# A hybrid decoder step: x loaded first, the embedding norm's scale and bias at the transposes' readout, state loads ahead of a weight load, sample tokens finished between V blocks

**Profile.** The page is one execution under the profiler, slowest core; times in us unless marked ns, Lnnn a source line. Parts: engine busy times, 40 slices in busy tenths (PEclk is TensorE's granted clock), DMA queues, the critical chain, the costliest instruction groups (busy, mean ns, idle before and its releaser), DMA issues.

```text
span 1113.0 us, 21176 instructions
## 1 busy us (share of the span) xinstructions
PE 1055.7 (95%) x6858; PEld 922.4 (83%) x6858; DVE 847.4 (76%) x1970; ACT 545.3 (49%) x1103; POOL 593.7 (53%) x557
## 2 busy tenths in 40 slices
PE   3999978979999999899999999999999999999993
PEld 3785675539989999899999999998888888888882
DVE  5926874353999999579999999836777777777777
ACT  2142131114567877655545444455555555555552
POOL 3992473016669999799999999781101011010101
PEclk9999997999999999899999999999999999999997
DMA  8340414435345555466666666558877777777751
GB/s 296 99 153 1 152 61 114 128 112 172 134 133 179 187 183 189 148 219 216 210 208 217 208 209 211 178 188 299 304 259 227 246 242 243 246 230 248 230 199 43
DMA packets 73646, 209.28 MB, mean 188 GB/s; under 512 B 11056, under 2 KB 20400, under 8 KB 73472
## 3 DMA queue, kind: packets, MB, share of 16 engines
q1 hardware_dynamic: 64384, 175.20, 46.5%
q0 software_dynamic: 9216, 33.56, 10.8%
HBM read 202.23 MB, written 4.73 MB: 186 GB/s over the span
## 4 chain that ended last, share of the span: by engine, by line
PE 86%; POOL 4%; DVE 3%; issue 3%; DMA 2%; SPq 1%; ACT 0%; POOLq 0%; ACTq 0%; DVEq 0%
PE bank L870 31%; PE bank L790 31%; PE bank L853 5%; PE bank L574 5%; POOL parts L1677 3%; PE bank L584 3%; PE bank L773 2%; PE bank L592 1%; PE bank L652 1%; PE bank L809 1%; PE bank L749 1%; PE bank L740 1%; DVE small L1123 1%; PE bank L633 1%; PE bank L671 1%
## 5 line engine op out<-in xcount | busy, mean ns | idle before, releaser
L905 ACT ACTIVATE parts<-raw 128x512 fp32r<-128x512 f32 x544 | 342.7, 632 | 349.3 <-PE bank L790 204.1
L1677 POOL TENSOR_TENSOR parts<-raw,parts 128x512 fp32r<-128x512 f32 x292 | 383.7, 1333 | 114.6 <-ACT parts L905 110.0
L790 PE MATMUL bank<-xw,parts 128*128 128x256 f32 (+1 forms) x3456 | 437.2, 287 | 6.5 <-POOL parts L1677 4.4
L790 PEld LDWEIGHTS bank<-xw,parts 128*128 128x128 f32 x3456 | 423.9, 191 | 7.9 <-POOL parts L1677 4.8
L870 PE MATMUL bank<-parts,w_hi 128*128 128x512 f32 x1024 | 315.4, 390 | 0.0
L1533 DVE TENSOR_TENSOR parts<-raw,parts 128x512 fp32r<-128x512 f32 x252 | 171.7, 692 | 95.5 <-ACT parts L905 94.6
L870 PEld LDWEIGHTS bank<-parts,w_hi 128*128 128x128 f32 x1024 | 192.2, 188 | 39.9 <-issue 0.4
L870 PE MATMUL bank<-parts,w_lo 128*128 128x512 f32 x512 | 199.4, 390 | 0.0
L1712 POOL DMA_INDIRECT v_got<-in_blocks,row_u x32 | 35.8, 1119 | 271.4 <-DVE acc_s L1562 263.6
L870 PEld LDWEIGHTS bank<-parts,w_lo 128*128 128x128 f32 x512 | 96.2, 188 | 20.0
L1491 DVE TENSOR_SCALAR hot_g<-bank,idx_t 128x128 f32<-128x128 f32 x256 | 102.7, 401 | 0.0
(11 more groups left out here) (305 smaller groups left out, 1038.4 us busy)
## 6 DMA issues: line engine op xcount, KB each, us to landing
raw<-in_blocks SPq DMA_DIRECT2D x272, 512.0 KB, 3.4
w_ring<-in_w_in SPq DMA_DIRECT2D x5, 2048.0 KB, 8.1
w_ring<-in_w_out SPq DMA_DIRECT2D x2, 2048.0 KB, 8.0
s_samp<-in_state SPq DMA_DIRECT2D x8, 256.0 KB, 6.1
rows_ln<-in_rows SPq DMA_DIRECT2D x4, 512.0 KB, 6.1
out_hg_sample<-s_samp SPq DMA_DIRECT2D x8, 256.0 KB, 4.6
rows_emb<-in_rows SPq DMA_DIRECT2D x2, 512.0 KB, 5.9
wglu<-in_w_glu SPq DMA_DIRECT2D x1, 1024.0 KB, 5.3
```

The costliest lines, as they stand in the source:

```text
L790: last = mm(b[:, 0:cols], w[:, a, :], xw[:, x, c, 0:cols], start=(c == 0 and (a, x) == (0, 0)), stop=(c == DC - 1 and a == 1))
L905: A(parts[:, q % 4, 0, :], raw[:, s % 4, (q % 2) * 512:(q % 2 + 1) * 512], ACT.Copy).then_inc(hi_ready, 1)
L1677: G.tensor_tensor(parts[:, q % 4, 1, :], raw[:, q // 2 % 4, (q % 2) * 512:(q % 2 + 1) * 512], parts[:, q % 4, 0, :].bitcast(F32), ALU.subt ...
```

**Starting point.**

| what | value |
|---|---|
| time, median of 3 runs | 1115.08 us (1114.35 to 1115.21) |
| profiled execution: its time, its span | 1114.75 us, 1113.0 us |
| TensorE (PE) busy | 1055.7 us, 95% of the span |
| VectorE (DVE), GpSimd (POOL), ScalarE (ACT) busy | 847.4, 593.7, 545.3 us |
| TensorE's waits for the first transpose, for `x_tok` after it | 14.2 us, 7.1 us |
| TensorE's wait for `s_samp` (the samples' state) | 3.1 us |
| last V product ends, last store is issued | 1094.4 us, 1110.0 us |
| granted TensorE clock from 165 to 181, 181 to 192, 192 to 203 us | 0.89, 0.64, 0.74 |
| granted TensorE clock from 20 to 151 and from 203 to 240 us | 1.00 |

**Computes.**

```python
xp = _layer_norm(jnp.concatenate([meta, x_prompt], axis=1), ln_emb_g, ln_emb_b)
xs = _layer_norm(x_sample, ln_emb_g, ln_emb_b)
# layer, for prompt (xp) and sample tokens (xs):
proj = x @ w_in + b_in                       # q, f, v, gate, u
o, s_hg_new = _hgrn2_chunked(q, k, v, logf, s_hg)   # s_hg: matrix state of the samples
o_hg = rms(o) * hg_norm_g * silu(gate)
y, s_re_new, s_im_new = _s5_scan(u, ...)
z = gelu(y); o_ssm = z * sigmoid(z @ w_glu + b_glu)
mix = concatenate([o_hg, o_ssm]) @ w_out
x = _layer_norm(DN_ALPHA * x + mix, ln1_g, ln1_b)
# expert layer: 8 heads choose 16 of 16384 experts for each token
e, g = chosen experts and their softmax weights
a = gelu(einsum('thkd,td->thk', u_tab[e], x))
ffn = einsum('thk,thkd->td', g * a, v_tab[e])
x = _layer_norm(DN_ALPHA * x + ffn, ln2_g, ln2_b)
```

**Change tried.**

- Start: ahead of the first weight load only the x tiles remain on the sync queue, the constants go on ScalarE's queue, and `rows_emb` moves to another place and is loaded about 150 us later. VectorE only standardizes (x minus mean, times 1/std, in one pass), with the next tile's statistics between; scale and bias are applied in channel layout, where they are one number for each partition, as the transposes are read (ScalarE and VectorE). The residual needs them in token layout too, so two passes over each tile are added ahead of the first layer norm's sum.
- Middle: the eight `s_samp` loads go ahead of the seventh weight load and of `w_glu`. The gate products go from GpSimd, between its levels, to VectorE, after `S` 1; ScalarE's wait for them falls away.
- End: the sample rows are added after every third V block instead of every fourth. The sample tokens' sum over heads runs on TensorE after V block 103, and their layer norm and store between the V blocks that follow. The last two V blocks are computed for token tile 0 and then for tile 1; residual and statistics go by halves of 512 columns, and tile 1's last pass stays on VectorE, in two halves with a store each.

```diff
@@ sync
-            for i in range(2):
-                sp.dma_start(rows_emb[:, i, :], rows_in[i, :].partition_broadcast(P)).then_inc(rows_sem, 16)
             sp.dma_start(x_tok[:, 1, :], x_prompt[112:240, :]).then_inc(x_in[1], 16)
...
             load_w(0)
+            sp.dma_start(cols[:, :], cols_in).then_inc(cols_sem, 16)
+            sp.dma_start(s5raw[:, :, :, :].rearrange("p a b c -> p (a b c)"), s5bc).then_inc(cols_sem, 16)
+            load_w(1)
             sp.dma_start(mask_words[:, :], masks_in).then_inc(masks_sem, 16)
-            load_w(1)
...
-            for n in range(3, 7):
+            for n in range(3, 6):
                 load_w(n)
-            sp.wait_ge(gate_done, 3)
-            sp.dma_start(wglu[:, :, :], w_glu.rearrange("(c p) e -> p c e", p=P)).then_inc(wglu_sem, 16)
             sp.wait_ge(hin_ready, 1)
             for b in range(NB):
                 sp.dma_start(s_samp[:, b, :, :], state[b].rearrange("h k v -> k h v")).then_inc(s0_sem, 16)
+            load_w(6)
+            sp.wait_ge(k_decayed, tiles_before(P) + 3)
+            sp.wait_ge(q_decayed, tiles_before(P) + 1)
+            for i in range(2):
+                sp.dma_start(rows_emb[:, i, :], rows_in[i, :].partition_broadcast(P)).then_inc(rows_sem, 16)
...
+            sp.wait_ge(gate_done, 3)
+            sp.dma_start(wglu[:, :, :], w_glu.rearrange("(c p) e -> p c e", p=P)).then_inc(wglu_sem, 16)
...
+            sp.wait_ge(y_sample_ready, 1)
+            sp.dma_start(y_sample, x_s[0:NG, :]).then_inc(out_sem, 16)
             sp.wait_ge(y_out_ready, 1)
             sp.dma_start(y_prompt[0:P, :], x_res[:, 0, :]).then_inc(out_sem, 16)
-            sp.wait_ge(y_out_ready, 2)
-            sp.dma_start(y_prompt[P:SEQ, :], x_res[:, 1, :]).then_inc(out_sem, 16)
-            sp.wait_ge(y_last_ready, 1)
-            sp.dma_start(y_sample, x_s[0:NG, :]).then_inc(out_sem, 16)
+            for i in range(2):
+                sp.wait_ge(y_last_ready, i + 1)
+                sp.dma_start(y_prompt[P:SEQ, 512 * i:512 * (i + 1)], x_res[:, 1, 512 * i:512 * (i + 1)]
+                             ).then_inc(out_sem, 16)
@@ tensor
-            with pe.Fori(1, NK // 2, 1) as i:
+            with pe.Fori(1, SUM_AT // 2, 1) as i:          # SUM_AT = 104
                 for s in range(2):
                     v_block(i, s)
             pe.wait_ge(v_added, NG)
             for half in range(2):
-                mm(bank[half][0:NG, :], sel_s[:, :], acc_s[:, half * 512:(half + 1) * 512],
-                   start=True, stop=True).then_inc(ys_full, 1)
+                last = mm(bank[0][NG * half:NG * half + NG, :], sel_s[:, :], acc_s[:, half * 512:(half + 1) * 512],
+                          start=True, stop=True, tile_position=(0, NG * half))
+            last.then_inc(ys_full, 1)
+            with pe.Fori(SUM_AT // 2, NK // 2 - 1, 1) as i:
+                for s in range(2):
+                    v_block(i, s)
+            for t in range(2):
+                for s in range(2):
+                    pe.wait_ge(wlo_ready, NK - 1 + s)
+                    for half in range(2):
+                        pe.wait_ge(lo_ready, V_HALF + 2 * (NK - 2 + s) + half + 1)
+                        for (w, a) in ((w_hi, 0), (w_hi, 1), (w_lo, 0)):
+                            last = mm(bank[4 + 2 * t + half][:, :], w[:, s, t * P:(t + 1) * P],
+                                      parts[:, 2 * s + half, a, :], start=False, stop=False,
+                                      skip_group_check=True)
+                        if s == 1:
+                            last.then_inc(y_full, 1)
@@ readout of the transposes, scalar and vector
+        def embed(op, eng, t, halves):
+            t0, n = TILES[t]
+            for i in halves:
+                computed(eng, "xT", t, i)
+                for k in range(4):
+                    c = 4 * i + k
+                    dst, src = x_t[:, c, t0:t0 + n], bank_of("xT", t, i)[:, k * n:(k + 1) * n]
+                    g, b = emb_g[:, c:c + 1], emb_b[:, c:c + 1]
+                    if eng is nc.scalar:
+                        last = op(dst, src, ACT.Identity, scale=g, bias=b)
+                    else:
+                        last = op(dst, src, g, b, ALU.mult, ALU.add)
+                readout(last, "xT", t, i)
...
-                for i in range(2):
-                    computed(act, "xT", t, i)
-                    readout(A(x_t[:, 4 * i:4 * i + 4, t0:t0 + n],
-                              bank_of("xT", t, i)[:, 0:4 * n].rearrange("p (c n) -> p c n", n=n), ACT.Copy),
-                            "xT", t, i)
+            act.wait_ge(consts_sem, 48)
+            for t in range(3):
+                deviation(0, t)
+                if t > 0:
+                    embed(A, act, t - 1, (0, 1) if t == 1 else (0,))
+            embed(A, act, 2, (0,))
@@ vector
+            def standardize(t):
+                n = TILES[t][1]
+                x = x_tok[:n, t, :]
+                dve.wait_ge(ln_std, t + 1)
+                link(V.reciprocal(rstd[:n, 3 + t:4 + t], rstd[:n, 3 + t:4 + t]))
+                V.tensor_scalar(x, x, mv[:n, 2 * t:2 * t + 1], rstd[:n, 3 + t:4 + t], ALU.subtract,
+                                ALU.mult).then_inc(x0_ready, 1)
...
             for t in range(3):
                 dve.wait_ge(x_in[t], 16 if t == 1 else 32)
-                layer_norm(x_tok[:n, t, :], t, n, rows_emb, 0, rows_sem, x0_ready)
+                statistics(x_tok[:TILES[t][1], t, :], t, TILES[t][1])
+                if t > 0:
+                    standardize(t - 1)
+            standardize(2)
+            dve.wait_ge(consts_sem, 48)
+            for t in (1, 2):
+                embed(V.tensor_scalar, dve, t, (1,))
...
+                if t == 1:                                  # after S 1
+                    for k, (_, m) in enumerate(TILES):
+                        dve.wait_ge(gate_s, (2, 3, 1)[k])
+                        link(V.tensor_tensor(gate[:m, k, :], gate[:m, k, :], gate_sig[k][:m, :], ALU.mult))
+                        V.tensor_tensor(gate[:m, k, :], gate[:m, k, :], rows_v[:m, 2, :], ALU.mult).then_inc(gate_done, 1)
...
+            dve.wait_ge(rows_sem, 32)
             for t, (t0, n) in enumerate(TILES):
+                link(V.tensor_tensor(x_tok[:n, t, :], x_tok[:n, t, :], rows_emb[:n, 0, :], ALU.mult))
+                link(V.tensor_tensor(x_tok[:n, t, :], x_tok[:n, t, :], rows_emb[:n, 1, :], ALU.add))
                 for i in range(2):
                     computed(dve, "mix", t, i)
...
+            xs = x_s[0:NG, :]
+            for n in range(2, NK):
+                low_part(V_ROUND, 2 * n)
+                low_part(V_ROUND, 2 * n + 1)
+                w_low(0, n)
+                if n % 3 == 2 and n // 3 < NG:
+                    add_row(n // 3)                         # before: a row for every fourth block
+                if n == SUM_AT + 1:
+                    dve.wait_ge(ys_full, 1)
+                    ...                                     # x_s = ALPHA * x_s + bank 0, by halves
+                if n == SUM_AT + 2:
+                    dve.wait_ge(yj_read, 2)
+                    statistics(xs, 2, NG)
+                if n == SUM_AT + 3:
+                    centre(xs, 2, NG, rows_ln2, rows2_sem)
+                if n == SUM_AT + 7:
+                    scale(xs, 2, NG, rows_ln2, 7, y_sample_ready)
             dve.wait_ge(res_back, 32)
             for t in range(2):
+                x = x_res[:, t, :]
                 for i in range(2):
+                    dve.wait_ge(y_full, 2 * t + i + 1)
                     xx = x_res[:, t, 512 * i:512 * (i + 1)]
...
+                    last = V.bn_stats(stats[:, 12 * t + 6 * i:12 * t + 6 * i + 6], xx)
+                link(last)
+                variance(t, P)
+                centre(x, t, P, rows_ln2, rows2_sem)
+                if t == 0:
+                    dve.wait_ge(ln_std, 8)
+                    V.reciprocal(rstd[:, 3:4], rstd[:, 3:4]).then_inc(centred, 1)
+                else:
+                    scale(x, t, P, rows_ln2, 9, y_last_ready, pieces=2)
@@ gpsimd
+            pool.wait_ge(x0_ready, 3)
             G.memset(toep[:, :, :].rearrange("p a s -> p (a s)"), 0.0).then_inc(zeroed, 1)
...
-                if h >= 16:
-                    ...                                     # the gate products, now on VectorE
```

More of the change, by code:

```diff
@@ L51 @@
 G_ROUND = U_ROUND + G_FIRST // 4
+SUM_AT = 104
 V_ROWS = (QB + NK) * NK
@@ L95, in trunk @@
         wglu = at("wglu", 15776, [P, 4, DHG])
-        rows_emb = at("rows_emb", 17824, [P, 2, D])
+        rows_emb = at("rows_emb", 33120, [P, 2, D])
         pool_tmp = at("pool_tmp", 19872, [P, 4, 256])
@@ L126, in trunk @@
         mask_words = at("mask_words", 40192, [P, 252], U32)
-        lane = at("lane", 40448, [P, 9])
+        lane = at("lane", 40448, [P, 9 + 2 * DC])
         u4 = at("u4", 40600, [P, NPAIR, NCH])
@@ L144, in trunk @@
         cm_scan = at("cm_scan", 24160, [P, 2, NPAIR, NCP])
```

(97 more changed lines are left out.)

9 lines of the change are left out of this document (removed).

**Forecast.** The prediction took TensorE to bound the kernel nearly everywhere, with the change acting where it stands idle. Gains of 6.0, 1.9 and 8.6 us less costs of 1.0, 1.3 and 0.7 gave 13.5 us, hence 1101.5 us, range 1096 to 1106.

**After the run.** Change in run time: -1.1%.

The changed kernel took 1102.32 us (median of 4 runs, 1097.15 to 1103.45) against 1114.71 us before (4 runs, 1114.21 to 1115.21) on the same chip. The ratio is 0.9885, 95% interval 0.9865 to 0.9905: faster by 1.2%, or 12.4 us. The profiled execution took 1102.21 us with a span of 1100.2 us, against a span of 1113.0 us before.

What follows compares the result with a forecast made beforehand.

Steps and rivals of the forecast that it cites:

- six terms: Whole kernel: 6.0 + 1.9 - 1.0 - 1.3 + 8.6 - 0.7 us, a gain of 13.5 us.
- The tail: After the last V product: VectorE ends 7 us behind it, the span 10 us behind; 8.6 us less.
- the start: Before the first projection: one standardizing pass and no wait for the norm's rows, a lasting gain of 6.0 us.
- the one on the row sums: V blocks: sums every third block make TensorE wait half a microsecond at 32 blocks; 1117 us, slower given 0.02.
- Taking the gates off GpSimd gives nothing, since VectorE sets that stretch: Middle: moving the gate products from GpSimd gains nothing, because VectorE already sets the time there.
- tile 2 done near 13.5: Start: with one standardizing pass of 0.7 to 1.3 us, the third x tile is standardized near 13.5 us.
- transposed and read by 15.8: Start: the third x tile's transposes are read out by 15.8 us, a gain of 6.0 us.
- The wait for the state: Middle: sample outputs start once S 1 is read instead of waiting until 173.57 for the state; 1.9 us gained.
- Little of the clock back: State products, 10.96 us for 16: the idle time ahead mostly stays, so little of the lost clock returns.
- The two added passes before the first layer norm: Before the first layer norm: passes of 1.28 us hide behind mix products except the last tile's, costing about 1.0 us.
- The heads' sum on TensorE: Between V blocks: the sample tokens' sum over heads now stands there, costing 1.3 us.
- the wait for the low part of the last block's expert weights: End of the V blocks: the split order makes TensorE wait for the last block's parts, costing 0.7 us.

**Why the prediction was right, and where it was wrong.**

The prediction was 1101.5 us with a range of 1096 to 1106, built from six terms that sum to a gain of 13.5 us; 1102.3 us was measured, a gain of 12.4, or 12.8 between the two profiled spans. The main cause of the gain is the one it named. The tail behind the last V product fell from 18.6 to 10.4 us, because the sample tokens' layer norm no longer stands behind the prompt tiles' and because VectorE starts on tile 0 before TensorE has finished tile 1. With the samples put behind again the tail took 5.3 us more; with the two tiles computed together again, 3.5 us more, less 0.8 that the V blocks took less. That the total came within 1 us is in part luck: the V blocks lost 4.0 us more than forecast and the start gained 2.2 less, while two that were given nothing gained 2.8 (the stretch of the gates) and 3.1 (the products with and after the samples' state, by the clock).

- The tail was given 8.6 us and gave 8.2. The two traces divide it: VectorE reached the reciprocal in tile 1's norm 6.0 us behind the last product instead of 9.3 (3.2 us, the earlier start), and from there to its end it took 1.6 us instead of 6.3 (4.7 us, the samples' chain gone and tile 1's last pass come to VectorE); 0.2 us lie in the stores. The 4.7 us need both edits. Before, tile 1's last pass took 3.6 us on ScalarE and GpSimd, against 1.4 on VectorE, and its store was issued 2.6 us ahead of the samples', so the samples alone could have given no more than about 2.6. No run had the one without the other.
- The step that failed is the one on the row sums. The prediction saw only their density, every third block instead of every fourth, as a risk to the V blocks. Density cost at most 0.4 us. What cost was that the first row moved from block 5 to block 2, ahead of its own indirect load of 5.92 us: VectorE stood 3.62 us, TensorE 2.40 us, and TensorE then ran at half clock for some 3 us. With the first row put back to block 5, at the same density, the kernel took 1097.8 us, 4.5 us less, and TensorE's V blocks 4.25 us less. The length of the load could have been read before: the median of these 32 loads was 5.3 us from issue to landing, the first was issued at 748.17, 2.3 us behind the first V product, and VectorE was done with block 2 at 750.5, some 3 us before such a load lands.
- "Taking the gates off GpSimd gives nothing, since VectorE sets that stretch" was wrong. VectorE did set the stretch from the first projection to the first output product, but three of its passes over `pre` (128 x 512 decay factors, multiplied in place) took 1.65 us while GpSimd multiplied the gates and 0.69 us when it did not. The stretch gained 2.8 us; with the gates back on GpSimd it lost 2.65 us. By the Trainium skill, SBUF — State Buffer, section Who interferes with whom, a `tensor_tensor` with both inputs in SBUF contends with GpSimd's reads, the ports that the two engines share are an exclusive lock, and the order of issue decides which of them blocks. The trace before agrees: GpSimd's gate product, begun first, ran until 149.99, and VectorE's pass ended at 150.55, 0.56 us later, where it takes 0.69 us alone.

```profile
148.39 1.60 POOL L1652 TENSOR_TENSOR gate<-gate,rows_v 128x512 f32<-128x512 f32 x1
...
148.90 1.65 DVE L1320 TENSOR_TENSOR pre<-pre 128x512 f32<-128x512 f32 x1
```

- The start was given 6.0 us and gave 3.8. The standardizing pass was taken rightly (0.81 us). The steps "tile 2 done near 13.5" and "transposed and read by 15.8" were not: tile 2 was done at 15.50, since its square root stood behind the readout of tile 0 on ScalarE, and the prediction let the readout keep pace with the transposes. Reading them chunk by chunk, with a scale and bias each, took ScalarE 5.65 us of work from 11.50 to 17.50 and VectorE 2.30 us to 17.73, and the first projection began at 17.98. In a kernel where ScalarE's square root for tile 2 stands ahead of tile 0's readout, tile 2 was done at 13.68, near the forecast, and the first projection began at 17.71, only 0.3 us sooner with the first tile standardized at the same time (9.44 and 9.42). So the readout sets it.
- The wait for the state was sized well: 1.9 us given, 1.84 measured. "Little of the clock back" was too low, by 3.1 us in all. The products of the sample outputs gained 1.6 us: they followed an idle stretch of 3.1 us before and of 1.3 us now, and the first 32 of them with the samples' state took 1.92 us instead of 3.25, with a granted clock of 1.00 instead of 0.85 in the 11.1 us ahead of the first state product. The 16 state products gained 1.9 us (9.08 instead of 10.96), of which 0.4 went to a new wait ahead of `glu`, whose own products took as long as before (11.20 and 11.25 us); `glu` is the gated product behind the state products. Counted from the first state product, the granted clock was 0.72 in the first 11 us and 0.79 in the 9.5 us up to the transposes of `o`, against 0.63 in the first 11 us and 0.75 in the next 11 before. Why the half clock set in 5.5 us behind the first state product instead of 3.1 is not shown. The first 32 sample products, before and after:

```profile
174.47 3.25 PE L718 MATMUL bank<-s_samp,q_mask 128*48 128x128 f32 x32
...
166.26 1.92 PE L739 MATMUL bank<-s_samp,q_mask 128*48 128x128 f32 x32
```

- The two added passes before the first layer norm were given 1.0 us and cost 0.84. The heads' sum on TensorE cost 0.98 us (1.3 given), and the wait for the low part of the last block's expert weights (`w_lo`) 0.42 (0.7 given).

Open: single runs about 4 to 6 us below their neighbours turn up with and without the change (1097.15 of the changed kernel, 1098.04 with the samples last, 1108.83 of the kernel before). No profile caught one. The first x tiles' landing differs between executions and moves the start by up to 1.2 us (17.67 against 18.90), which is not enough for it. One run of the changed kernel (1097.15) was as fast as those with the first row after block 5, so the 4.5 us between the two kernels rest on their medians and on the two traces.

**What to carry to other kernels.**

When a consumer of a load is moved in an in-order engine, compare its new place with the load's issue plus its measured landing time, above all at the first turn of a loop, where nothing was fetched ahead. An engine that is busy all along a stretch can still be slowed by another engine's work: compare the duration of one instruction of one shape where the other works and where it does not. Work that only trails the last product of a long accumulation should be put between products, and the last accumulation steps ordered so that one output tile is complete early.

**What the runs showed of the hardware.**

- A VectorE `tensor_tensor` of 128 x 512 with both inputs in SBUF took 0.69 us without, and 1.65 us beside, a GpSimd `tensor_tensor` of 1.60 to 1.76 us.
- A wait of 2.40 us of a TensorE that had been busy from 500 us on was followed by products at half clock, 0.427 us instead of 0.227 for 512 columns, from 746.5 to about 749.5: without the wait the V blocks took 4.25 us less, not 2.4.
- ScalarE read 128 x 512 from a bank in 0.60 us with one instruction before, and in 1.51 us with four instructions of 128 columns.
